# Three branch norms taken in two halves, and a regrouping of filler matmuls

## What was changed

1. A branch norm has two roots. The own part is squared when the own columns of the product are done; TensorE sums it between the sample matmuls and the closing matmul by ones, and ScalarE takes its root. The sample part follows with a sum and a root of its own.
2. The multiplication by the next norm's gain no longer follows the residual. A new tile x_scaled holds x times the next gain, and the branch gain is multiplied by the next gain into rows[:, 0]. The tile for the next product is then one multiply and one add in each part; x_mid is computed behind it.
3. keep_clock behind branch norms 1 and 2 is gone.
4. In FILL_PLAN the six places around the memory grams hold 4, 1, 1, 2, 1, 1 parts, where they held 2, 2, 2, 2, 1, 1.

```diff
-FILL_PLAN = [N_BEFORE] + [3, 2, 2, 2, 1, 1] + [1, 1, 1, 2] + [2] * (3 * NC - 1) + [0]
+FILL_PLAN = [N_BEFORE] + [5, 1, 1, 2, 1, 1] + [1, 1, 1, 2] + [2] * (3 * NC - 1) + [0]
 FILL_PLAN[1] += len(FILL_PARTS) - sum(FILL_PLAN)
...
                 own_product(bank, b, x_own, x_smp, nk, width, taken, False, t, sums)
+                if norm is not None:
+                    pe.wait_ge(own_squared, BRANCHES.index(norm[0]) + 1)
+                    mm(ps[:, norm[1], 0:1], const("same_token"), stat[:, 0:1]).then_inc(own_summed, 1)
                 pe.wait_ge(smp_step, steps_of(n))
...
+            def copy_sums(n, bank):
+                pe.wait_ge(row_squared, n + 1)
+                mm(ps[:, bank, 1:2], const("same_copy"), stat[:, 1:2]).then_inc(row_summed, 1)
...
-            shared_product(R_OUT, 6, t_rows, t_copies, T_MIX)
-            row_sums(N_MIX, 0)
-            keep_clock(4, WARM)
+            shared_product(R_OUT, 6, t_rows, t_copies, T_MIX, norm=(N_MIX, 0))
+            copy_sums(N_MIX, 1)
...
             def branch_norm(n, product, bank, stat_bank):
-                square_rows(flat(bank), product)
-                rows_root(n, stat_bank)
+                src = flat(bank)
+                act.wait_ge(own_done, OWN_STEP[product])
+                go(tile_b[:, 0:HW], src[:, 0:HW], ACT.Square, accum_out=stat[:, 0:1]).then_inc(own_squared, 1)
+                act.wait_ge(own_summed, BRANCHES.index(n) + 1)
+                link_a(go(root[:, 0:1], ps[:, stat_bank, 0:1], ACT.Ln, scale=1.0 / D, bias=EPS_NORM))
+                go(root[:, 0:1], root[:, 0:1], ACT.Exp, scale=-0.5).then_inc(own_rooted, 1)
+                act.wait_ge(product_done, product + 1)
+                go(tile_b[:, HW:ROW], src[:, HW:ROW], ACT.Square, accum_out=stat[:, 1:2]).then_inc(row_squared, 1)
+                act.wait_ge(row_summed, n + 1)
+                link_a(go(root[:, 1:2], ps[:, stat_bank + 1, 1:2], ACT.Ln, scale=1.0 / D, bias=EPS_NORM))
+                go(root[:, 1:2], root[:, 1:2], ACT.Exp, scale=-0.5).then_inc(row_rooted, 1)
...
+            def scale_next(gain, x):
+                tt(rows[:, 0], rows[:, gain], rows[:, gain + 1], ALU.mult)
+                return tt(x_scaled[:, :], x[:, :], rows[:, gain + 1], ALU.mult)
...
             def branch_add(n, bank, gain, x, out, t=None):
-                dve.wait_ge(row_rooted, n + 1)
+                rooted = (own_rooted, BRANCHES.index(n) + 1), (row_rooted, n + 1)
+                if t is not None:
+                    for a, part in enumerate(PARTS):
+                        dve.wait_ge(*rooted[a])
+                        link_v(stt(tile_a[:, part], flat(bank)[:, part], root[:, a:a + 1], rows[:, 0, part], ALU.mult, ALU.mult))
+                        tt(tile_a[:, part], tile_a[:, part], x_scaled[:, part], ALU.add).then_inc(row_ready_v, 1)
                 for a, part in enumerate(PARTS):
+                    dve.wait_ge(*rooted[a])
                     link_v(stt(tile_b[:, part], flat(bank)[:, part], root[:, a:a + 1], rows[:, gain, part], ALU.mult, ALU.mult))
-                    ins = tt(out[:, part], tile_b[:, part], x[:, part], ALU.add)
-                    if t is None:
-                        ins.then_inc(out_ready, 1)
-                        continue
-                    ins.then_inc(x_ready, 1)
-                    counts["x"] += 1
-                    dve.wait_ge(x_ready, counts["x"])
-                    tt(tile_a[:, part], x_mid[:, part], rows[:, gain + 1, part], ALU.mult).then_inc(row_ready_v, 1)
+                    tt(out[:, part], tile_b[:, part], x[:, part], ALU.add).then_inc(out_ready if t is None else x_ready, 1)
```

More of the change, by code:

```diff
@@ L181 @@
 N_MIX, N_HQ, N_O, N_HF, N_F = range(5)
+BRANCHES = [N_MIX, N_O, N_F]
 FF_BANKS = [(6, 0), (2, 4), (0, 2)]
@@ L318, in hybrid_step @@
     silu = buf("silu", [P, ROW])
+    x_scaled = buf("x_scaled", [P, ROW])
     t_own = buf("t_own", [P, KT, OWN])
@@ L407, in hybrid_step @@
     row_squared, row_summed, row_rooted, x_ready = sem("row_squared"), sem("row_summed"), sem("row_rooted"), sem("x_ready")
+    own_squared, own_summed, own_rooted = sem("own_squared"), sem("own_summed"), sem("own_rooted")
     score_done, peak_ready, prob_ready, prob_scaled, prob_turned, prob_a, prob_v, att_done = (sem(n) for n in (
@@ L629, in row_part, with shared_product @@
                     sample_part(bank, others[:, k, :], slot(b + k), D, k == 0, k == KT - 1).then_inc(tile_done, 1)
-            def shared_product(n, bank, x_own, x_smp, t=None, sums=None):
+            def shared_product(n, bank, x_own, x_smp, t=None, sums=None, norm=None):
                 b, nk, width, taken = PRODUCTS[n]
                 own_product(bank, b, x_own, x_smp, nk, width, taken, False, t, sums)
+                if norm is not None:
+                    pe.wait_ge(own_squared, BRANCHES.index(norm[0]) + 1)
+                    mm(ps[:, norm[1], 0:1], const("same_token"), stat[:, 0:1]).then_inc(own_summed, 1)
                 pe.wait_ge(smp_step, steps_of(n))
@@ L998, in _ @@
             turn(T_ATT, 6, tile_a)
-            shared_product(R_O, 0, t_rows, t_copies, T_ATT)
-            row_sums(N_O, 2)
-            keep_clock(6, WARM)
+            shared_product(R_O, 0, t_rows, t_copies, T_ATT, norm=(N_O, 2))
+            copy_sums(N_O, 3)
             turn(T_HF, 4, tile_a)
@@ L1022, in _ @@
             pe.wait_ge(silu_ready, 3)
-            shared_product(R_DOWN, 0, lambda k: f_own[:, k, :], lambda k: f_smp[:, k, :], T_F + 2)
-            row_sums(N_F, 2)
+            shared_product(R_DOWN, 0, lambda k: f_own[:, k, :], lambda k: f_smp[:, k, :], T_F + 2, norm=(N_F, 2))
+            copy_sums(N_F, 3)
         @block.scalar
@@ L1177, in take_own, with square_rows @@
                 go(dst.rearrange("p (a j) t -> p j a t", j=blocks), src, ACT.Copy).then_inc(row_a, 1)
-            def square_rows(src, product=None):
-                if product is not None:
-                    act.wait_ge(own_done, OWN_STEP[product])
+            def square_rows(src):
                 go(tile_b[:, 0:HW], src[:, 0:HW], ACT.Square, accum_out=stat[:, 0:1])
-                if product is not None:
-                    act.wait_ge(product_done, product + 1)
                 go(tile_b[:, HW:ROW], src[:, HW:ROW], ACT.Square, accum_out=stat[:, 1:2]).then_inc(row_squared, 1)
@@ L1586, in _ @@
             link_v(tt(tile_a[:, :], tile_a[:, :], gate[:, 1], ALU.mult))
+            dve.wait_ge(own_landed, 16)
+            link_v(scale_next(1, x_res))
             for part, done, n in [(PARTS[0], own_done, RW_STEP), (PARTS[1], tile_done, B_RW + NP)]:
@@ L1594, in branch_add @@
             def branch_add(n, bank, gain, x, out, t=None):
-                dve.wait_ge(row_rooted, n + 1)
+                rooted = (own_rooted, BRANCHES.index(n) + 1), (row_rooted, n + 1)
[4 more added lines that the diff above has]
+                        tt(tile_a[:, part], tile_a[:, part], x_scaled[:, part], ALU.add).then_inc(row_ready_v, 1)
                 for a, part in enumerate(PARTS):
+                    dve.wait_ge(*rooted[a])
                     link_v(stt(tile_b[:, part], flat(bank)[:, part], root[:, a:a + 1], rows[:, gain, part], ALU.mult, ALU.mult))
-                    ins = tt(out[:, part], tile_b[:, part], x[:, part], ALU.add)
-                    if t is None:
-                        ins.then_inc(out_ready, 1)
-                        continue
-                    ins.then_inc(x_ready, 1)
-                    counts["x"] += 1
-                    dve.wait_ge(x_ready, counts["x"])
-                    tt(tile_a[:, part], x_mid[:, part], rows[:, gain + 1, part], ALU.mult).then_inc(row_ready_v, 1)
-            dve.wait_ge(own_landed, 16)
+                    tt(out[:, part], tile_b[:, part], x[:, part], ALU.add).then_inc(out_ready if t is None else x_ready, 1)
             branch_add(N_MIX, 6, 1, x_res, x_mid, T_HQ)
@@ L1613, in _ @@
             take_smp(T_Q, 6, t_smp[:, :, :], R_Q)
+            dve.wait_ge(x_ready, 2)
+            link_v(scale_next(3, x_mid))
             for part, js, done, n in [(PARTS[0], slice(0, 2), own_done, SCORE_STEP), (PARTS[1], slice(2, 3), score_done, 1)]:
```

## The program it belongs to

```python
def rms_norm(x, g):
    y = x * lax.rsqrt(jnp.mean(x * x, axis=-1, keepdims=True) + NORM_EPS)
    return y * g

mixed = (g_a * y_a + g_b * y_b) @ w_out
x = x + rms_norm(mixed, g_mix_post)          # branch norm 1
h = rms_norm(x, g_x_pre);  q = h @ w_q
...                                          # attention, o
x = x + rms_norm(o @ w_o_x, g_x_post)        # branch norm 2
h = rms_norm(x, g_ffn_pre)
f = (silu(gate) * up) @ w_down               # gate, up = split(h @ w_gate_up)
x = x + rms_norm(f, g_ffn_post)              # branch norm 3
```

## Where the time went without the edit

| what | value |
| --- | --- |
| time, median of 3 runs | 427.22 us (422.59 to 429.29) |
| the profiled execution | 426.23 us |
| its span on the slowest core (core 5) | 424.5 us |
| spans of cores 2, 3, 4, 5 | 423.3, 424.1, 423.3, 424.5 us |
| spans of cores 0, 1, 6, 7 | 411.0, 414.5, 408.8, 413.1 us |
| TensorE busy on core 5 | 389.2 us (92%) |
| VectorE busy | 262.9 us (62%) |
| ScalarE busy | 105.2 us (25%) |
| chain that ended last, by engine | PE 83%, DVE 6%, DMA 6%, ACT 2% |

### Profiler output for the unedited kernel

One profiled execution on the slowest core, in us unless ns is written; L12 is line 12 of the kernel. 1 busy time (PEld: TensorE's weight loads), 2 busy tenths in 40 slices (PEclk: granted clock), 3 DMA queues, 4 the chain that ended last, 5 costly groups with the idle time before them and its releaser, 6 DMA issues.

```text
span 424.5 us, 7543 instructions; the slowest of 8 cores (408.8 to 424.5 us)
## 1 busy us (share of the span) xinstructions
PE 389.2 (92%) x3131; PEld 223.9 (53%) x3131; DVE 262.9 (62%) x599; ACT 105.2 (25%) x201; POOL 21.7 (5%) x32
## 2 busy tenths in 40 slices
PE   0799999999897998999999998999999999999994
PEld 0598888787451343655787884333433333344332
DVE  0633586585899967677223212779355975858992
ACT  1450264444436003421122012011321300111001
POOL 4000000000200062100000002000000000000000
PEclk9999999999999998999999999999888888888886
DMA  7989621122299991399932249999979799999920
GB/s 177 282 222 241 175 68 49 52 65 83 77 286 334 305 327 53 87 316 241 299 102 69 97 128 287 332 324 344 329 254 289 211 320 325 330 326 333 333 97 37
DMA packets 45138, 91.32 MB, mean 215 GB/s; under 512 B 2960, under 2 KB 25632, under 8 KB 44592
## 3 DMA queue, kind: packets, MB, share of 16 engines
q1 hardware_dynamic: 43472, 82.20, 62.6%
q0 software_dynamic: 1344, 8.06, 6.2%
q10 hardware_dynamic: 288, 0.58, 0.4%
HBM read 89.78 MB, written 1.05 MB: 214 GB/s over the span
## 4 chain that ended last, share of the span: by engine, by line
PE 83%; DVE 6%; DMA 6%; ACT 2%; issue 1%; SPq 0%; DVEq 0%
PE ps L610 23%; PE ps L586 15%; PE ps L783 7%; PE ps L787 7%; PE ps L595 7%; DMA w_slot<-in_w_in 3%; PE ps L626 3%; DMA x_fm<-in_x_win 3%; PE ps L650 2%; PE ps L884 2%; PE ps L896 1%; PE ps L863 1%; PE ps L691 1%; PE ps L800 1%; PE ps L720 1%
## 5 line engine op out<-in xcount | busy, mean ns | idle before, releaser
L586 PE MATMUL ps<-x_fm,w_slot 128*128 128x257 f32 x288 | 68.4, 396 | 13.1 <-DVE x_fm L1256 13.1
L586 PEld LDWEIGHTS ps<-x_fm,w_slot 128*128 128x128 f32 x288 | 56.1, 198 | 23.6 <-issue 13.5
L787 PE MATMUL ps<-w_slot,mem_fm 128*128 128x512 f32 x64 | 33.9, 649 | 1.0 <-issue 1.0
L1424 DVE SCALAR_TENSOR_TENSOR conv_y<-glu_t,prm,conv_y 128x64 f32<-128x64 f32 x120 | 27.1, 278 | 0.0
L626 PE MATMUL ps<-w_slot,h_own 128*64 128x512 f32 x96 | 24.1, 624 | 2.9 <-DMA w_slot<-in_w_in 2.9
L610 PE MATMUL ps<-w_slot,t_own 128*64 128x512 f32 (+1 forms) x100 | 26.3, 659 | 0.4 <-ACT t_own L1177 0.4
L783 PE MATMUL ps<-mem_fm,w_more 128*128 128x256 f32 x96 | 23.9, 392 | 0.0
L610 PE MATMUL ps<-w_more,t_own 128*64 128x512 f32 (+1 forms) x92 | 22.8, 645 | 0.0
L1576 DVE SCALAR_TENSOR_TENSOR smp_sum<-w_more,t_smp,smp_sum 128x512 f32<-128x512 f32 (+1 forms) x30 | 19.6, 719 | 0.0
L1269 DVE TENSOR_TENSOR ext<-ps,x_root 128x514 f32<-128x514 f32 x9 | 6.2, 689 | 21.1 <-PE ps L586 16.9
L1522 DVE TENSOR_TENSOR state<-ps,state 128x256 f32<-128x256 f32 x8 | 3.4, 425 | 25.5 <-PE ps L897 25.5
(11 more groups left out here) (351 smaller groups left out, 655.8 us busy)
## 6 DMA issues: line engine op xcount, KB each, us to landing
w_slot<-in_w_in SPq DMA_DIRECT2D x38, 512.0 KB, 8.7
w_slot<-in_w_gate_up SPq DMA_DIRECT2D x10, 512.0 KB, 8.4
w_slot<-in_w_v SPq DMA_DIRECT2D x8, 512.0 KB, 6.9
w_more<-in_w_gate_up SPq DMA_DIRECT2D x8, 512.0 KB, 7.5
w_late<-in_w_gate_up SPq DMA_DIRECT2D x8, 512.0 KB, 12.5
w_slot<-in_w_down SPq DMA_DIRECT2D x8, 512.0 KB, 12.8
w_more<-in_w_k SPq DMA_DIRECT2D x6, 512.0 KB, 12.1
w_more<-in_w_down SPq DMA_DIRECT2D x6, 512.0 KB, 16.2
```

Of the source, the lines that this page charges most:

```text
L586: ins = mm(ps[:, bank + a, 0:HALF], w[:, k, :], x_fm[:, k, HALF * a:HALF * a + HALF], start=(k == 0), stop=(k == KT - 1))
L787: ins = mm(fill_out(f), mem_fm[:, k, P * m:P * m + P], slot(B_V + k)[:, HW * a:HW * a + HW], start=(k == 0), stop=(k == KT - 1))
L1424: stt(y, src, w, y, ALU.mult, ALU.add).then_inc(conv_step, 1)
```

## A guess before measuring

TensorE on cores 2 to 5, at a granted clock of 0.81, was taken to set the end. Savings of 2.1 + 2.5 + 1.5 + 1.2 = 7.3 us, all on the path, gave 420 us, range 414 to 426.

## Measured

Faster: a run takes 1.0% less time than it did.

| | before | after |
| --- | --- | --- |
| median of 19 executions each | 429.29 us (420.18 to 450.57) | 419.32 us (416.94 to 466.78) |
| ratio, after to before | | 0.9897, 95% interval 0.987 to 0.9923 |
| profiled execution | 426.23 us | 418.06 us |
| span of its slowest core | 424.5 us (core 5) | 416.3 us (core 3) |

The kernel is 1.0% faster, 4.4 us of 427.22; forecast were 7.3 us, by a sum of 6.1 us for the norms and 1.2 us for the fills. The medians lie 10 us apart because the ratio leaves out executions in which one die is held back at a low clock.

A forecast was written before the change was run, and what follows sets the result against it.

The forecast's parts named there:

- 6.1 us for the norms: Branch norms 1, 2 and 3: shorter lines of small steps save 2.1, 2.5 and 1.5 us.
- the line of small steps at a norm: Norm 1, sample's square to sample's transposes: 5.34 us shrinks to 2.7 us, and shortening this line shortens the kernel.
- forecast 2.1 and 2.5: Norms 1 and 2: 2.5 us saved each, of which norm 1 gives 0.4 back as VectorE computes x_mid after the tile.
- All of the sum was to lie on the path: Whole kernel: the savings at the three norms and the grams, 7.3 us, all shorten the path.
- Norm 3, forecast 1.5 us: Norm 3, which has no transposes: the own multiply and add leave the path, saving 1.5 us.
- Two more parts of fill ahead of the first memory gram: Memory grams: two parts fill TensorE's idle time, 1.8 us, less some 0.6 us waiting for memory roots: 1.2 us gained.
- the wait for the memory roots came as forecast: Memory grams: some 0.6 us of the 1.8 us filled comes back as a wait for the memory roots.
- The end was said to be set by cores 2 to 5 at 0.81: Kernel's end: TensorE on these cores sets it, at clock 0.81 behind the first branch norm; others end 10 us or more earlier.
- The strongest way to the other side: From the first norm on: without keep_clock the clock falls on all cores or sooner on cores 2 to 5, giving 431 us.

## Afterwards

### Why the prediction was right or wrong

The kernel got faster by 1.0%, 4.4 us (ratio 0.9897, interval 0.987 to 0.9923). The prediction said faster by 7.3 us, to 420 us. The direction was right, and so was the way in which the line of a norm gets shorter; the sum was too large, not all of it lay on the path, one of its terms had the wrong sign, and a large part of the gain came by a way that the prediction had counted as a danger.

The main cause of the outcome is the granted clock on the slowest cores, beside about 2 us at full clock: on one chip the mean span of cores at full clock was 410.7 us after and 412.5 before. In the kernel before pairs of cores fell to 0.81 at about 294 us, behind the three matmuls of keep_clock that followed the first branch norm, and stayed there to the end; such cores ended at 424.6 to 428.9 us on average, by chip, and those at full clock at 412.5 to 415.2; the change took these matmuls out, and in its first 19 executions none of 152 cores had the mean clock that such a fall gives (0.926 to 0.94). In the two profiles the slowest core ended at 424.5 us with 0.81 in its tail, and at 416.3 with full clock there. With the kernel before and only keep_clock left out such cores vanished (0 of 48, against 16 of 88 beside it); with the split norms and keep_clock put back they returned in five executions of six, and the median was 428.0 us as for the kernel before, where the kernel after had 418.7 beside it. Other falls to 0.81, that begin earlier or later, come with and without keep_clock (14% and 16% of the cores had a mean below 0.926). In the old kernel without it they were so frequent (18 of 48 cores below 0.926) that no gain in time is shown (the mean of all executions was 442.0 us, beside 442.5).

Point by point:

- What shortens the line of small steps at a norm (ScalarE's square and root, VectorE's scaling) was to shorten the kernel. The line became shorter by 2.9 us, a little more than the 2.5 forecast: own tile and sample tile were ready 2.41 us behind the sample's square, forecast 2.7, before 5.34. The step that failed is the next one, that all of it stays on the path. By the end of the next product 1.7 and 1.6 us were left at norms 1 and 2, forecast 2.1 and 2.5. The prediction saw at norm 1 that VectorE computes x_mid behind the tile and starts its sample sums late; it left out that the same holds at norm 2. Nor did it count that in the kernel after, without keep_clock, the clock falls to 0.50 behind norm 2, for some 3 us on seven of eight cores.
- All of the sum was to lie on the path, 6.1 us of it from the norms. That step failed. On a core at full clock the last product waits for its last weight tile, in the kernel before as well (landing at 398.07 us, end 8 us later). The split norms without keep_clock and with the old plan of fills gave 2.6 us at full clock on one chip and 2.1 on another. With half the bytes of w_down left out of the loads in both kernels they gave 4.7 us (408.5 to 403.8 us), about the 1.7, 1.6 and 1.2 us of the three norms. With keep_clock in both kernels they gave 1.8 us (412.5 to 410.7), and without it in either 6.2 (419.3 to 413.1), since there the old norms lose 4 us to the half clock. The prediction took the chain of the one core at 0.81, where TensorE was the limit, for that of the kernel; the cores at 1.00, the next limit, had to be read too.
- Norm 3, forecast 1.5 us: 1.2 us between the landing of the last tile and the end. Mechanism right, a little smaller.
- Two more parts of fill ahead of the first memory gram were to gain 1.2 us. Wrong in sign: the new plan alone cost 1.9 us at full clock (415.5 us, against 413.6 before). The idle time was filled and the wait for the memory roots came as forecast (0.67 us), but TensorE then stopped for 1.05 to 2.8 us inside a block of 128 small matmuls, after the 108th, on all 24 cores profiled with the new plan, and mostly came out of it at half clock (0.50): two parts took up to 3.78 us instead of 1.98. With the old plan 27 of 56 cores stopped there. That the stop is a wait for instructions is argued: the packet of instructions that the DMA view shows just before came about 4 us later on a core with the stop than on one without.
- The end was said to be set by cores 2 to 5 at 0.81, and that was taken as given for the kernel after. That step failed most. The fall at 294 us was a result of the code: after the change no core of the profile has it, and all eight end at 411.9 to 416.3 us. The strongest way to the other side, that the lack of keep_clock brings the clock down, is half true: it brings half clock (0.50) for a few us behind the norms (the old norms lost 4 us at full clock, and such stretches are what their profile shows), and it takes away the 0.81 that lasted from 294 us to the end.

The pieces at full clock do not add up exactly: 2.6 less 1.9 is 0.7 us, and the whole change gave 1.8 (standard errors 0.3 to 0.7 each, on different chips). Open is what in keep_clock brings on the fall, since the products behind it are nearly as dense (TensorE busy for 7.13 of 8 and 5.91 of 6 us on core 5 of the kernel before), and how much of the 4.4 us it makes: the rest behind the 2 us at full clock is put down to it by argument, as the ratio mixes executions with and without such cores. That part of the gain is luck, as the prediction did not foresee it.

### What to carry to other kernels

When some cores of a profile run at a lower granted clock than others, read the tail of one of each kind before summing: the slow ones show what limits at their clock, the fast ones what limits next, and a change may move cores from one kind to the other. Matmuls that are there only to keep the clock up are to be measured with all cores, by executions counted: here the kernels with them had a mean of 0.926 to 0.94 on 83 of 344 cores, those without on 6 of 392, and what the old norms got in exchange was 4 us at full clock (415.2 against 419.3). Work moved into an idle gap is only free if what follows the gap was not held up by something that the old order hid, here VectorE's sums and, as it seems, the supply of instructions. And one core before beside one core after can mislead by some us: the two shown here from gram to gram differ by 4.1 us, the averages over eight cores by 1.2.

### What the runs showed of the hardware

- Falls to 0.81 also ended before the kernel did. In the profile of the kernel before without keep_clock core 0 had a mean clock of 0.81 from 112 to 270 us, 0.92 from 270 to 380 and 1.00 from 380 us on; core 4 had 0.80 from 20 to 200 us, 0.96 from 200 to 380 and 1.00 from 380 us on.
- At norm 2 TensorE of core 0 of the kernel after stood still three times, for 0.59, 0.55 and 0.36 us, and behind it the granted clock was 0.57 from 324 to 328 us, with TensorE busy throughout. Core 2 had the same three waits and kept 1.00 from 318 to 330 us, so what sets off the half clock is not shown.
- TensorE stood still in a block of 128 short matmuls (2.23 us without the stop) with nothing to wait for that the profile shows, by argument for want of instructions: it stopped after the 108th on all 24 cores with the new plan of fills, for 1.05 to 2.8 us, and on one to six of eight cores in the profiles with the old one, for 0.6 to 2.1 us.
- The weight stream ran at 323 to 329 GB/s per core from 340 to 380 us in the profile before, with all eight cores loading: 325 to 329 on the four cores at full clock, 323 to 326 on the four at 0.81.
